# Early loads of a hybrid S5, HGRN2 and PEER layer: inputs rearranged on the host, high parts of x and of two weight units made by ScalarE

**Trace summary.** The page is one execution under the profiler, slowest core; times in us unless marked ns, Lnnn a source line. Parts: engine busy times, 40 slices in busy tenths (PEclk is TensorE's granted clock), DMA queues, the critical chain, the costliest instruction groups (busy, mean ns, idle before and its releaser), DMA issues.

```text
span 1786.2 us, 15387 instructions
## 1 busy us (share of the span) xinstructions
PE 1543.3 (86%) x4664; PEld 770.9 (43%) x4664; DVE 1202.3 (67%) x2605; ACT 727.7 (41%) x1881; POOL 732.7 (41%) x620
## 2 busy tenths in 40 slices
PE   6889989999998888888888887979898887979786
PEld 4677767767443333323233332323233332323222
DVE  7978656453658766667676666766666777666664
ACT  2331345320145544444444444544444444444443
POOL 4876421200154444444444444434444444444441
PEclk9999989999999999999999999999999999999999
DMA  7632322146499999999999999999999999999994
GB/s 192 109 51 71 80 86 83 36 165 259 165 388 421 421 421 421 422 421 422 422 421 421 421 422 420 422 422 421 421 419 421 422 414 421 407 423 422 421 422 204
DMA packets 123619, 591.24 MB, mean 331 GB/s; under 512 B 11264, under 2 KB 48304, under 8 KB 56832
## 3 DMA queue, kind: packets, MB, share of 16 engines
q0 software_dynamic: 75488, 542.28, 74.4%
q1 hardware_dynamic: 46224, 46.87, 8.1%
q10 hardware_dynamic: 1824, 1.11, 0.3%
HBM read 584.85 MB, written 4.19 MB: 330 GB/s over the span
## 4 chain that ended last, share of the span: by engine, by line
DMA 41%; PE 35%; DVE 13%; ACT 5%; POOL 3%; issue 3%; SPq 0%; DVEq 0%; POOLq 0%
DMA arena<-in_peer_uv,idxU 40%; PE PS L964 16%; DVE arena L1026 5%; DVE arena L1415 4%; PE PS L934 4%; PE PS L722 3%; PE PS L909 3%; PE PS L897 2%; PE PS L840 1%; PE PS L712 1%; ACT arena L666 1%; DMA w_in_s<-in_w_in 1%; PE PS L820 1%; PE PS L801 1%; ACT arena L662 1%
## 5 line engine op out<-in xcount | busy, mean ns | idle before, releaser
L964 PE MATMUL PS<-arena 128*128 128x512 f32 x2048 | 986.4, 616 | 188.6 <-ACT arena L666 186.8
L483 POOL DMA_INDIRECT arena<-in_peer_uv,idxU x512 | 562.4, 1098 | 846.7 <-PE PS L964 681.0
L1415 DVE CUSTOM_DVE_ANT_0 arena<-arena 128x1024 f32<-128x1024 f32 x512 | 626.3, 1224 | 404.7 <-DMA arena<-in_peer_uv,idxU 404.5
L964 PEld LDWEIGHTS PS<-arena 128*128 128x128 f32 x2048 | 367.1, 192 | 773.0 <-ACT arena L666 438.7
L660 ACT ACTIVATE arena<-acts 128x1 f32<-128x1 f32 x512 | 103.5, 202 | 649.3 <-DVE acts L1415 648.4
L1026 DVE TENSOR_TENSOR arena<-arena 128x512 f32<-128x512 f32 (+12 forms) x215 | 203.6, 960 | 37.5 <-ACT arena L598 32.7
L666 ACT ACTIVATE arena<-sq,arena 128x128 f32<-128x128 f32 x512 | 205.5, 401 | 16.7
L662 ACT ACTIVATE arena<-arena,gates 128x1 f32<-128x1 f32 x512 | 150.8, 295 | 16.6
L411 POOL TENSOR_TENSOR w_lo<-w_in_s,w_hi 128x1024 fp32r<-128x1024 f32 x33 | 84.3, 2557 | 111.4 <-ACT w_hi L558 111.2
L722 PE MATMUL PS<-x_hi,w_lo 128*128 128x512 f32 x256 | 107.9, 422 | 22.4 <-DVE x_lo L1026 11.4
L934 PE MATMUL PS<-arena 128*128 128x512 f32 x256 | 119.9, 592 | 0.4 <-DMA arena<-in_w_pq 0.4
(11 more groups left out here) (185 smaller groups left out, 1169.1 us busy)
## 6 DMA issues: line engine op xcount, KB each, us to landing
w_in_s<-in_w_in SPq DMA_DIRECT2D x36, 512.0 KB, 3.7
arena<-in_w_pq SPq DMA_DIRECT2D x8, 1024.0 KB, 16.0
arena<-in_peer_uv,idxU POOLq DMA_INDIRECT x512, 20.0
arena<-in_w_o SPq DMA_DIRECT2D x2, 2048.0 KB, 15.6
arena<-in_xT SPq DMA_DIRECT2D x4, 512.0 KB, 9.0
arena<-in_w_pa SPq DMA_DIRECT2D x1, 2048.0 KB, 8.5
arena<-in_w_pb SPq DMA_DIRECT2D x1, 2048.0 KB, 8.1
arena<-in_x SPq DMA_DIRECT2D x4, 512.0 KB, 5.0
```

Of the source, the lines that this page charges most:

```text
L483: pool.indirect_dma_start(uv[b].rearrange("p a d -> p (a d)"), None, peer_uv, bass.IndirectOffsetOnAxis(idxU[n % 2][:, k:k + 1], 0)).then_ ...
L964: last = pe.matmul(PS[:, 4 + 2 * (tile % 2) + e], diag[:, m % NDIAG], uv[m % NBUF][:, 1, 512 * e:512 * e + 512], start=head == 0 and k == ...
L1415: dve.tensor_tensor_reduce(uv[m % NBUF][:, 0], uv[m % NBUF][:, 0], x1[:, n // HEADS], 1.0, 0.0, ALU.mult, ALU.add, acts[n % 2][:, k:k + 1] ...
```

**Starting point.**

| what | value |
|---|---|
| median of 3 runs | 1786.81 us (1786.77 to 1788.16) |
| the profiled execution: its own time, its span | 1787.99 us, 1786.2 us |
| busy: PE, DVE, ACT, POOL | 1543.3, 1202.3, 727.7, 732.7 us |
| first 20 us: DVE, ACT, POOL busy | 10.20, 1.51, 0.55 us |
| first 20 us: mean DMA rate | 251 GB/s |
| most slices of the gather stage: mean DMA rate | 420 to 422 GB/s |
| 20 to 30 us: PE busy, granted clock | 7.71 us, 0.68 |

**Task.**

```python
proj = x @ w_in[l]                      # (512, 1024) @ (1024, 4608)
u_s5, q_h, f_h, i_h, g_h, gate_a, gate_b = split(proj)
y_a = s5_branch(u_s5, lam, b, c, d_skip, log_step, w_glu, b_glu)   # 32 groups, 64 complex states each
y_b = hgrn2_branch(q_h, f_h, i_h, g_h, lb, gnorm_w)
merged = sigmoid(gate_a) * (y_a @ w_pa) + sigmoid(gate_b) * (y_b @ w_pb)
x = layer_norm(ALPHA * x + merged @ w_o, ln1_g, ln1_b)
ffn = peer_layer(x, peer_w_q, sub_keys, peer_u, peer_v)   # 8 heads x top 16 experts for each token
x = layer_norm(ALPHA * x + ffn, ln2_g, ln2_b)

# in s5_branch, what the early parameter work makes:
dt = exp(log_step)[:, None]
lam_bar = exp(lam * dt)
b_bar = ((lam_bar - 1.0) / lam)[..., None] * b_mat
```

**Patch.** On the host, w_in becomes `w_units` (36 units, each 128 partitions of 4 KB in one run), xT is laid out by partition, the S5 matrices B and C become one array of 128 x 2048, and twelve narrow arrays become one of 128 x 118, `columns`. In the kernel, a unit and a quarter of x are each read in one run of 4 KB for each partition (before, runs of 512 bytes and of 2 KB), and ScalarE's queue has 2 transfers where it had 18. ScalarE makes the high parts of x, then the first exponential, then the high parts of units 1 and 2; VectorE made all of those high parts before. VectorE keeps the high part of unit 0, its low part and the low parts of x.

```diff
@@ -72,9 +73,8 @@
     return m + 2 - (m - U_V) % 2 if U_V <= m < U_G else m + 1
 
 
-def hybrid_layer(nc, x, xT, w_in, lam_re, lam_im, b_re, b_im, c_re, c_im, d_skip, log_step, w_glu, b_glu,
-                 lb_logits, gnorm, w_pa, w_pb, w_o, ln1_g, ln1_b, w_pq, keysT, peer_uv, ln2_g, ln2_b,
-                 square_consts, sign_consts, iota16, level_masks, out):
+def hybrid_layer(nc, x, xT, w_units, s5_matrices, columns, w_glu, w_pa, w_pb, w_o, ln1_g, ln1_b, w_pq, keysT, peer_uv, ln2_g, ln2_b,
+                 square_consts, iota16, level_masks, out):
     with ExitStack() as ctx:
         def sb(name, shape, dt=F32):
             return ctx.enter_context(nc.sbuf_tensor(name, shape, dt))
...
@@ -123,6 +123,7 @@
         wtmp = part(122, [8, L + 1, GH])
         Ksb = part(144, [G, P])
         X, Xs, CX, CXs, BB, BBs = (part(48 + 2 * i, [G, GH]) for i in range(6))
+        s5_mat = part(48, [4 * G * GH])
         small = part(60, [G * 32])
         Wnat = [part(176 + 4 * i, [8, L, GH]) for i in range(2)]
         wsum = part(192, [8, L, GH])
...
@@ -186,15 +187,13 @@
 
         sq = sb("sq", [P, 3, P])
         ident, JT, mean = sq[:, 0, :], sq[:, 1, :], sq[:, 2, :]
-        sgn2 = sb("sgn2", [P, 2])
-        sgn, nsgn = sgn2[:, 0:1], sgn2[:, 1:2]
+        cols = sb("cols", [P, N_COLS])
+        sgn, nsgn = (cols[:, c:c + 1] for c in (3 * G + 5 * CH, 3 * G + 5 * CH + 1))
         iot = sb("iot", [P, K])
         masks = sb("masks", [P, LEVELS + 1, P], U8)
         eps = sb("eps", [P, 2])
-        dsk = sb("dsk", [P, CH])
-        bgl = sb("bgl", [P, CH])
-        gnw = sb("gnw", [P, CH])
-        lbl = sb("lbl", [P, 2, CH])
+        lbl = cols[:, 3 * G:3 * G + 2 * CH].rearrange("p (a h) -> p a h", a=2)
+        dsk, bgl, gnw = (cols[:, 3 * G + a * CH:3 * G + (a + 1) * CH] for a in (2, 3, 4))
         lbs = sb("lbs", [P, 4, CH])
         lb, olb = lbs[:, 0, :], lbs[:, 1, :]
         cp = sb("cp", [P, 2, SCAN, G])
...
@@ -213,7 +212,7 @@
             return PS[:, 4 + 2 * (lv % 2) + h // 2, T // 2 * (h % 2):T // 2 * (h % 2 + 1)]
 
         def sm(i):
-            return small[:, G * i:G * (i + 1)]
+            return cols[:, G * i:G * (i + 1)] if i < 3 else small[:, G * i:G * (i + 1)]
 
 
         zU = nc.dram_tensor("zU", [CH, P, L, NC], F32, kind="Internal").ap()
...
@@ -329,7 +329,7 @@
         result_ready = sem("result_ready")
         out_stored = sem("out_stored")
 
-        N_PAR = 4 + 8 + 2 + 4
+        N_PAR = 2
         N_CST = 4
 
         block = ctx.enter_context(nc.Block())
...
@@ -342,12 +342,11 @@
             def load_unit(m):
                 if m >= RING:
                     sp.wait_ge(unit_computed, slot_free_after(m - RING))
-                col = UNIT_COLS[m]
-                sp.dma_start(w_in_s[:, m % RING], kp(w_in[:, col:col + P])).then_inc(w_in_loaded[m % RING], 16)
+                sp.dma_start(w_in_s[:, m % RING], w_units[m]).then_inc(w_in_loaded[m % RING], 16)
 
             load_unit(0)
             for i in range(4):
-                sp.dma_start(xTs[:, 2 * i:2 * i + 2], kp(xT)[:, 2 * i:2 * i + 2]).then_inc(xT_loaded[i], 16)
+                sp.dma_start(xTs[:, 2 * i:2 * i + 2], xT[:, 2 * i:2 * i + 2]).then_inc(xT_loaded[i], 16)
             load_unit(1)
             load_unit(2)
             sp.dma_start(sq[:, :, :], square_consts).then_inc(constants_loaded, 16)
...
@@ -399,7 +398,7 @@
             pool.memset(eps[:, 1:2], RMS_EPS).then_inc(constants_loaded, 8)
 
             for m in range(1, AHEAD):
-                pool.wait_ge(first_w_high, m + 1)
+                pool.wait_ge(next_w_high, m)
                 pool.tensor_tensor(w_lo[:, m], w_in_s[:, m], w_hi[:, m], ALU.subtract).then_inc(w_low_ready, 1)
             split = [AHEAD]
 
...
@@ -498,23 +497,23 @@
         @block.scalar
         def _(act):
 
-            for half in range(2):
-                rows = slice(NS * half, NS * half + NS)
-                act.dma_start(sm(0)[rows, :], lam_re).then_inc(params_loaded, 16)
-                act.dma_start(sm(1)[rows, :], lam_im).then_inc(params_loaded, 16)
-                act.dma_start(X[rows], (b_re, b_im)[half]).then_inc(params_loaded, 16)
-                act.dma_start(Xs[rows], (b_im, b_re)[half]).then_inc(params_loaded, 16)
-                act.dma_start(CX[rows], (c_re, c_im)[half]).then_inc(params_loaded, 16)
-                act.dma_start(CXs[rows], (c_im, c_re)[half]).then_inc(params_loaded, 16)
-            act.dma_start(sm(2), log_step.partition_broadcast(P)).then_inc(params_loaded, 16)
-            act.dma_start(lbl[:, :, :], lb_logits).then_inc(params_loaded, 16)
-            act.dma_start(dsk[:, :], d_skip).then_inc(params_loaded, 16)
-            act.dma_start(bgl[:, :], b_glu).then_inc(params_loaded, 16)
-            act.dma_start(gnw[:, :], gnorm).then_inc(params_loaded, 16)
-            act.dma_start(sgn2[:, :], sign_consts).then_inc(params_loaded, 16)
-
+            act.dma_start(cols[:, :], columns).then_inc(params_loaded, 16)
+            act.dma_start(s5_mat, s5_matrices).then_inc(params_loaded, 16)
+
+            def high_x(i):
+                act.wait_ge(xT_loaded[i], 16)
+                act.activation(x_hi[i][:, :, :], xTs[:, 2 * i:2 * i + 2], ACT.Copy).then_inc(x_high_ready, 1)
+
+            def high_w(m):
+                act.wait_ge(w_in_loaded[m], 16)
+                act.activation(w_hi[:, m], w_in_s[:, m], ACT.Copy).then_inc(next_w_high, 1)
+
+            for i in range(4):
+                high_x(i)
             act.wait_ge(params_loaded, 16 * N_PAR)
             act.activation(sm(3), sm(2), ACT.Exp).then_inc(step_sizes, 1)
+            for m in range(1, AHEAD):
+                high_w(m)
             act.wait_ge(bound_exps, 1)
             act.activation(lbs[:, 2:4, :], lbs[:, 2:4, :], ACT.Exp).then_inc(bound_exps, 1)
             act.wait_ge(angles_ready, 1)
...
@@ -1034,21 +1033,13 @@
                 chain(tt(outi, t, outi, ALU.add))
 
 
-            def split_high(m):
-                dve.wait_ge(w_in_loaded[m], 16)
-                dve.tensor_copy(w_hi[:, m], w_in_s[:, m]).then_inc(first_w_high, 1)
-
-            split_high(0)
+            dve.wait_ge(w_in_loaded[0], 16)
+            dve.tensor_copy(w_hi[:, 0], w_in_s[:, 0]).then_inc(first_w_high, 1)
             dve.wait_ge(first_w_high, 1)
             tt(w_lo[:, 0], w_in_s[:, 0], w_hi[:, 0], ALU.subtract).then_inc(w_low_ready, 1)
             for i in range(4):
-                ks = slice(2 * i, 2 * i + 2)
-                dve.wait_ge(xT_loaded[i], 16)
-                dve.tensor_copy(x_hi[i][:, :, :], xTs[:, ks]).then_inc(x_high_ready, 1)
                 dve.wait_ge(x_high_ready, i + 1)
-                tt(x_lo[i][:, :, :], xTs[:, ks], x_hi[i][:, :, :], ALU.subtract).then_inc(x_low_ready, 1)
-            for m in range(1, AHEAD):
-                split_high(m)
+                tt(x_lo[i][:, :, :], xTs[:, 2 * i:2 * i + 2], x_hi[i][:, :, :], ALU.subtract).then_inc(x_low_ready, 1)
 
             dve.wait_ge(params_loaded, 16 * N_PAR)
             chain(tt(lb, lbl[:, 0, :], lbl[:, 1, :], ALU.max))
...
@@ -1499,20 +1489,31 @@
     def columns(v):
         return v.reshape(CH, P).T
 
+    def by_state(v):
+        return v.transpose(1, 0, 2).reshape(NS, G * GH)
+
+    def by_state_c(v):
+        return v.transpose(2, 0, 1).reshape(NS, G * GH)
+
+    consts = shape_constants()
+    b_re, b_im = by_state(a["s5_b_re"][0]), by_state(a["s5_b_im"][0])
+    c_re, c_im = by_state_c(a["s5_c_re"][0]), by_state_c(a["s5_c_im"][0])
+    lam_re, lam_im = a["s5_lam_re"][0].T, a["s5_lam_im"][0].T
+    w_in = a["w_in"][0].reshape(KD, P, -1)
     data = {
-        "x": a["x"][0], "xT": a["x"][0].T, "w_in": a["w_in"][0],
-        "lam_re": a["s5_lam_re"][0].T, "lam_im": a["s5_lam_im"][0].T,
-        "b_re": a["s5_b_re"][0].transpose(1, 0, 2), "b_im": a["s5_b_im"][0].transpose(1, 0, 2),
-        "c_re": a["s5_c_re"][0].transpose(2, 0, 1), "c_im": a["s5_c_im"][0].transpose(2, 0, 1),
-        "d_skip": columns(a["s5_d"][0]), "log_step": a["s5_log_step"][0],
-        "w_glu": a["s5_w_glu"][0], "b_glu": columns(a["s5_b_glu"][0]),
-        "lb_logits": a["hgrn_lb_logits"].reshape(2, CH, P).transpose(2, 0, 1),
-        "gnorm": columns(a["hgrn_gnorm_w"][0]),
+        "x": a["x"][0], "xT": a["x"][0].T.reshape(KD, P, T).transpose(1, 0, 2),
+        "w_units": np.stack([w_in[:, :, c:c + P].transpose(1, 0, 2) for c in UNIT_COLS]),
+        "s5_matrices": np.block([[b_re, b_im, c_re, c_im], [b_im, b_re, c_im, c_re]]),
+        "columns": np.concatenate(
+            [np.tile(lam_re, (2, 1)), np.tile(lam_im, (2, 1)), np.tile(a["s5_log_step"][0], (P, 1)),
+             a["hgrn_lb_logits"].reshape(2, CH, P).transpose(2, 0, 1).reshape(P, 2 * CH), columns(a["s5_d"][0]),
+             columns(a["s5_b_glu"][0]), columns(a["hgrn_gnorm_w"][0]), consts.pop("sign_consts")], axis=1),
+        "w_glu": a["s5_w_glu"][0],
         "w_pa": a["w_pa"][0], "w_pb": a["w_pb"][0], "w_o": a["w_o"][0],
```

(9 more changed lines are left out.)

**Forecast.** The prediction took a chain of waits from VectorE's early work through GpSimd and TensorE as the bound; 4.6 + 4 - 2 = 6.6 us, some 7.5 with faster unit loads, gave 1779.3 us, 1774.5 to 1784.5 eight times in ten.

**Effect.** The kernel needs nearly the same time, 0.25% less.

In one session the changed kernel took 1782.64 us (median of 14 runs, 1781.59 to 1785.07) and the kernel before 1787.28 us (14 runs, 1785.62 to 1788.76). The ratio is 0.9975, 95% interval 0.9967 to 0.9983: 4.6 us off, between 3.0 and 5.9 us by the interval. The profiled execution of the changed kernel took 1781.89 us with a span of 1780.1 us.

What follows compares the result with a forecast made beforehand.

Steps and rivals of the forecast that it cites:

- its sum: Whole kernel: 4.6 + 4 - 2 = 6.6 us off, some 7.5 us with the faster unit loads.
- the gap between its last low part of x and its chain: VectorE, 18.00 to 22.60 us, before the S5 parameter work: it vanishes, worth 4.6 us.
- earlier transfers: Start of the kernel: wider packets and few parameter transfers bring x and the parameters some 3 to 5 us earlier.
- ScalarE's longer copy: High copies moved to ScalarE: its copy is longer than VectorE's, which takes away about 1 us.
- The term that was mis-sized: VectorE's small operations: GpSimd, starting its low parts earlier, overlaps more of them and holds them up, costing about 1 us.
- The term that was misplaced: Weight units: faster unit loads raise the gain from 6.6 us to some 7.5 us.
- Whether it can be carried: At GpSimd's first product: up to about 9 us can pass, through 4.66 us of idle time and GpSimd coming earlier.
- GpSimd follows TensorE's unit 1: Before GpSimd's first product: GpSimd comes earlier because TensorE's unit 1, at 22.18 us, should start 4 to 6 us earlier.
- The way to the other side: Early loads: parameters land behind the weights, ScalarE holds TensorE's second unit; with GpSimd's blocking near 1790 us; slower 0.04.

**Why the prediction was right in direction and its sum too large.**

**The main cause.** The kernel became 4.6 us faster (interval 3.0 to 5.9) because GpSimd's first three long operations end 5.16 us earlier. They are the low parts of weight units 1 and 2 and a clearing of 3.5 us, and VectorE's chain of parameter operations gets past them only when the clearing has ended: at 23.43 us and not at 28.59 us. From there to GpSimd's first product it took 34.0 us before and 33.9 us now, so the product came 5.20 us earlier (57.37 for 62.57 us), and so did TensorE's last turn (102.50 for 107.70 us). GpSimd begins earlier because the high part of unit 1, for which it waits, is done at 15.07 us and not at 19.71 us (4.64 us); the other 0.5 us is a wait for unit 2's high part that is gone.

**What the start of the chain was worth.** The forecast took VectorE's earlier start for the gain: 4.6 us from the gap between its last low part of x and its chain, and 3 us from earlier transfers (4 us less 1 us for ScalarE's longer copy). The gap was 4.60 us and is gone, and the last low part of x ends 2.96 us earlier, so the chain does begin 7.65 us earlier (14.95 for 22.60 us). But this start is not what sets the first product. With all the new arrays and the copies still on VectorE the chain began at 16.96 us; with only w_in and x laid out anew, at 24.38 us. In both the clearing ended at 25.1 us, and the first product came at 58.62 and at 59.07 us: 7.42 us of start were worth 0.45 us. Over these two, the changed kernel and two traces of the kernel before, the first product came 33.5 to 34.0 us behind the clearing's end, while the chain's start differed by 9.4 us. Only a chain that starts well ahead of GpSimd's low parts gains by it: with the old arrays and the copies on ScalarE it began 1.07 us ahead of them, and the first product came 32.8 us behind the clearing's end. That the 3 us fit so well is luck in the number: the last piece of x landed 3.32 us earlier (12.72 for 16.04 us) and not 4, and ScalarE's longer copy cost 0.37 us (1.06 for 0.69 us) and not 1.

**What the arrays and the moved copies gave.** With all the new arrays but the copies on VectorE the kernel took 2.65 us less than before. With the copies on ScalarE but the old arrays it took 1.85 us less, since ScalarE issued 18 transfers until 11.62 us before it could copy. At the last turn these two gave 3.97 and 1.98 us, and both together 5.20 us, so the two do not quite add; two traces of the kernel before differ by 0.67 us at that turn.

**The term that was mis-sized.** I took 1 us off for GpSimd's operations that hold up VectorE's small ones; it was 2.45 us. The mechanism was named, but the size was missed, and so was that it decides the whole stage. Each low part of GpSimd takes 2.4 us, and a pair of the chain beside it is held until it ends (the second pair ended at 20.01 us, the second low part at 19.97 us). Before the change the first of them held up a copy ahead of the chain for 1.4 us (2.11 us where it takes 0.69), now both fall into the chain, which costs one more pair of its operations 2.2 us (2.48 us where they took 0.28). The other 0.25 us is the operation that meets the clearing (3.41 for 3.16 us). That this is the mechanism was shown twice: with GpSimd's 3.5 us clearing moved to the start the first product came 3.32 us earlier and the kernel took 1778.39 us, 8.4 us under before; with the low parts of units 1 and 2 on VectorE, which adds 2.5 us to its work, the first product came 5.06 us earlier and the kernel took 1777.47 us. The Trainium skill's page "SBUF — State Buffer", section "Who interferes with whom", says that VectorE and GpSimd share a pair of ports. VectorE needs it in its two-port modes, which operations with one input such as `tensor_scalar` can enter, and whichever engine issues first holds it for the whole instruction while the other fully blocks; an operation of VectorE with two inputs in SBUF contends only with a GpSimd operation that reads there. By that rule the wait is as long as the other engine's operation has left to run, and the traces agree: VectorE's `tensor_scalar` of 0.18 us took 3.41 us and ended at 23.46 us, GpSimd's clearing at 23.43 us. In the kernel before, a pair of two-input operations at 25.15 us took 0.28 us beside the same clearing, which only writes, and a pair at 22.79 us took 2.44 us beside a low part, which reads.

**The term that was misplaced.** I added 0.9 us for faster loads of the weight units, as a small gain of its own. For the later units it was nothing: they landed sooner (over all 36 units a median of 3.3 us from issue, 3.7 before), but the stage from the first product to the last turn took 45.13 us in both traces. What sets the gain is when unit 1's high part lets GpSimd begin, and the earlier loads of the units and of x did most of that. Before, VectorE waited until 19.02 us for unit 1 to land, and GpSimd's low parts began at 19.79 us. With only w_in and x laid out anew they began at 16.22 us, with all the new arrays and VectorE's copies at 16.52 us, with ScalarE's copies and the old arrays at 19.62 us, with both changes at 15.15 us. If this term is left out and 2.45 us are taken for the blocking, the sum is 7.6 - 2.4 = 5.2 us, which is what reached the last turn; but this only counts the change of the chain's start and length over again, and shows no cause.

**Whether it can be carried.** The forecast was that up to about 9 us pass GpSimd, with 4.66 us of idle time and the rest from GpSimd coming earlier. In the changed kernel GpSimd came 5.2 us earlier and its idle time stayed at 4.66 us. With the low parts on VectorE the last turn came 10.23 us before that of the kernel before, and the idle time was down to 0.87 us: more passed than I said. The step that was wrong is that GpSimd follows TensorE's unit 1. That unit came 4.13 us earlier (18.05 for 22.18 us), as forecast, but TensorE then waited 2.91 us. ScalarE waits for the same chain before it takes unit 0 from TensorE (at 25.84 us in the changed kernel, at 20.88 us with the low parts on VectorE), TensorE's unit 2 and GpSimd's next work follow ScalarE's, so GpSimd comes earlier with the chain. With the low parts on VectorE TensorE no longer waited there, so this way of coming earlier is used up in that kernel. The idle time is a weak measure by itself: a second trace of the kernel before has 1.90 us of it where the first has 4.66.

**The way to the other side.** I feared that the parameters land behind the weights. In the changed kernel they did not: the exponential that waits for them ran at 13.69 us, right behind ScalarE's last copy of x. With the copies on VectorE and all the new arrays it ran at 9.55 us. But with only w_in and x laid out anew and the 18 parameter transfers kept, the parameters were there at 24.38 us, 5.6 us later than before (18.79 us). Thus the two large parameter arrays are what kept that fear from coming true. How the queues share the engines was not tried by itself. The Trainium skill's page "DMA: Bandwidth & Descriptors", section "Queues, rings and completion order", says that each DMA engine goes round the queues and drains a whole packet from one before it turns to the next. By that rule packets with longer runs on the weights' queue slow a queue of many short ones, and the runs agree in direction, with 13.0 us for the last 1 KB transfer where it was 7.6.

**From the last turn to the end.** The medians show 4.6 us of the 5.2 us at 102.50 us, and 5.2 lies within their interval. Over the second trace of the kernel before, the lead at the last turn is 4.53 us. Between single traces the gain is blurred further on: these two traces of the kernel before differ by 2.4 us in the stage of HGRN2's levels alone, and by 3.5 us in their spans (1786.2 and 1782.7 us).

**What to carry to other kernels.**

When an engine's chain of small operations is moved to an earlier time, list what the neighbour on GpSimd will be doing at that time: on VectorE a 0.2 us operation that meets a 3.5 us clearing costs 3.4 us. Where the chain runs into such a neighbour, look at when the neighbour's work ends and what lets it begin: here the time at which weight unit 1's high part let GpSimd begin set the first product, and 7.4 us of the chain's own start were worth 0.45 us. Work of GpSimd that depends on nothing belongs at the start of its program, while VectorE still waits for its first transfer; that one moved line was worth 3.3 us at the first product, where this change's arrays and copies together gave 5.2. And an engine that is to help early should not be the one that issues many transfers: here 18 of them held ScalarE until 11.6 us.

**What the runs showed of the hardware.**

- A small transfer can be slowed by longer runs on another queue: with 4 KB runs for w_in and x the last parameter transfer of 1 KB took 13.0 us to land, with 512-byte and 2 KB runs 7.6 us.
- Whether a VectorE operation is held up depends on both operations: beside GpSimd's clearing, which only writes, a pair with two inputs took 0.28 us (started 0.08 us behind it) and an operation with one input 3.16 us; beside a subtraction of GpSimd, which reads, a pair with two inputs took 2.44 us.
- A handover between the two engines can be worth 2.4 us: in two executions of one program VectorE's pair began 0.19 and 0.16 us ahead of GpSimd's subtraction, and once the pair took 4.54 us and once the subtraction 4.46 us. What decides it wasn't tried.
- The first quarter of x landed later with all the new arrays (its high part began at 8.26 us for 6.62 us) and the last one earlier. With only w_in and x laid out anew it began at 6.58 us, so the two large parameter arrays delay it. TensorE began 2.01 us later for it (10.72 for 8.71 us), which cost nothing, since TensorE still waited 2.91 us for ScalarE before unit 2.
